# Expert weights in runs of 8 KB, and both blocks of a wide item through each unit of the output product

## Chip, cores and metric

One core of one Trainium2 chip runs the kernel. The metric is device time in microseconds (us).

## What is computed

The reference is one layer of a diffusion backbone over 256 latent tokens with a context prefix of 256, width 1024, all in fp32. A mixer (convolution branch, gated linear attention branch, merge gates, output projection) is followed by a mixture of experts: a router picks 4 of 32 experts for each token, and each expert is a clamped SwiGLU of width 1024. Only this second half is touched:

```
hid = h[rows] @ w1[e] + b1[e]                 # w1[e]: 1024 x 2048
x_glu = min(hid[:, ::2], 7);  x_lin = clip(hid[:, 1::2], -7, 7)
y = (x_glu * sigmoid(1.702 * x_glu) * (x_lin + 1)) @ w2[e] + b2[e]   # w2[e]: 1024 x 1024
acc[rows] += y * weight
```

Gate and linear columns of w1 alternate: column 2f is the gate and 2f+1 the linear part of hidden value f, and f is also a row of w2.

## The kernel before

The first 470 us are the mixer and the router; the rest is a loop over **items**. An item is one expert with up to 128 of its tokens. It has two blocks of 64 tokens, A and B. With these inputs there are 31 items. In 28 of them the tokens fit in block A (narrow); three are wide and use both blocks: items 2, 4 and 22, counted from 0. The table load of line 1182 runs once in an item (31 times), and the eight transposes of line 741 once in a block (34 blocks).

**Weights.** An item needs 12 MB, in 12 **units** of 1 MB, each an SBUF tile of 8 KB in every partition, filled by one DMA that SyncE issues (`item_weights`, line 863). Units 0 to 3 hold the left half of w1's columns (pair 0), each for two 128-row steps of the contraction (k); units 4 to 7 the right half (pair 1); units 8 to 11 w2, two row steps each. One DMA has 256 runs of 4 KB. There is one set of 12 tiles. SyncE refills a tile for the next item when TensorE has counted it used (`unit_used`, line 858), in order of units. Item 0's weights are loaded during the mixer, a few of them early (line 870).

**TensorE in an item** (`item_pe`, line 752): the product with w1, pair 0 and then pair 1, through `product` (line 714), each unit for [B, A] in turn; the scatter of block A of the item before (line 765; a narrow item makes it after the gather, line 785); eight 128x128 transposes for each block, which turn hid (tokens by columns) into columns by tokens and part gate from linear columns (`transpose_hid`, line 732: the stationary operand is every second fp32 of a 256-column piece of hid); the gather of the next item's tokens; then the product with w2. In a wide item this product is made for block B with all four units (line 791, without counting them used) and then for block A again with all four (line 794, each counted used). PSUM bank 7 takes A's output, bank 5 B's. In a wide item bank 7 is also block B's pair 1 of the next product, so that TensorE waits for `y_out[A]` ahead of pair 1 (line 761).

**The others.** ScalarE copies hid out of PSUM after each pair (line 1180 waits for `unit_used`), applies the sigmoid, copies the gathered tokens, and scales y (lines 1194, 1211). VectorE adds the bias, clamps and multiplies (`swiglu`, line 1574), and makes y's low part (`finish`, line 1613), which counts `y_out`. GpSimd has no part in the loop. The bias b1 is brought into the layout of the hidden columns once, by 16 transposes of `b1_rows` at line 447, whose stationary operand is every second fp32 too.

`hid_tile` and `place` map the 128-column pieces of hidden values to the order in which VectorE keeps them:

```
g, half = divmod(slot, 2)
return (NF // P) * (g // 2) + 2 * half + g % 2
```

Of the kernel before, what the change touches and what calls it, by code (L numbers as in the profile page):

```python
# [36 lines left out]
P = 128  # L37
# [18 lines left out]
def build(nc, x, c, ctx_tokens, c_ctx, w_ada, b_ada, g_mix_norm, w_in, w_dw, b_dw, g_conv_ln, b_conv_ln,  # L56
          w_conv_out, w_alpha, b_alpha, g_gla_norm, w_gla_out, w_out, g_ffn_norm, w_router, b_router,
          w_exp_in, b_exp_in, w_exp_out, b_exp_out, g_final, out, debug=None):

    _, SEQ, D = x.shape  # L60
    LCTX = ctx_tokens.shape[1]
    T = LCTX + SEQ
    KT = D // P
# [43 lines left out]
    late = ada(2) + ada(3) + ada(4) + ada(5)  # L107
# [6 lines left out]
    NSTREAM = len(stream)  # L114
    NRING = 3
    MOD_DVE = 5
    UK, UN = 2, 2 * NF
    UPP = KT // UK
    PAIRS = 2 * FF // UN
    UPI = UPP * (PAIRS + 1)  # L120
    JH = FF // P // 2


# [3 lines left out]
    def at(name, kb, shape, dt=F32):  # L127
        return nc.alloc_sbuf_tensor_at(name, list(shape), dt, offset=base + int(kb * KB))
# [19 lines left out]
    ident = small("ident", [P, P])  # L148
# [36 lines left out]
    b1_rows = at("b1_rows", 92, [E, 2 * FF])  # L185
# [35 lines left out]
    m = at("m", 152, [P, LAT_TT, D])  # L221
# [18 lines left out]
    blocks = rt("blocks", [P, ITEMS_OF_ONE, E])  # L240
# [5 lines left out]
    rankT = rt("rankT", [E, LAT_TT, P])  # L246
    probT = rt("probT", [E, LAT_TT, P])

    unit = [at(f"unit{n}", 8 * n if n < 6 else 100 + 8 * (n - 6), [P, UK, UN]) for n in range(UPI)]
# [18 lines left out]
    with stack:  # L268
        def sem(name):
            return stack.enter_context(nc.semaphore(name))  # L270
# [27 lines left out]
        unit_used, items_done = sem("unit_used"), sem("items_done")  # L298
        hid_out, ht_full, ht_out, y_out = both("hid_out"), both("hidT_full"), both("hidT_out"), both("y_out")
        glu_ok, sig_ok, hs_ok = both("glu_ok"), both("sig_ok"), both("hs_ok")  # L300
        xs_full, xs_out = sem("xs_full"), sem("xs_out")
# [28 lines left out]

            return eng.value_load(item_wide[0:1, bass.ds(i, 1)], min_val=0, max_val=1)

        def hid_tile(slot):


            g, half = divmod(slot, 2)
            return (NF // P) * (g // 2) + 2 * half + g % 2


        chunk_used = []  # L340
# [3 lines left out]
        def _(pe):  # L344
# [96 lines left out]
            b = d_open()  # L441
            for part in range(2):
                for slot in range(FF // P):
                    j = hid_tile(slot)
                    cols = b1_rows[:, j * 2 * P:(j + 1) * 2 * P].rearrange("e (m two) -> e two m", two=2)[:, part, :]
                    g = part * (FF // P) + slot
                    ins = pe.transpose(b[:, g * E:(g + 1) * E], cols, ident[0:E, 0:E])
            ins.then_inc(d_full, 1)
            pe.wait_ge(bias_in, 5 * 16)

# [260 lines left out]
            gather((1,), xs0_banks)  # L711
            pe.wait_ge(d_empty, nd[0])

            def product(i, n, blocks, dst, tokens_of, uses=True):

                for m in range(UPP):
                    w = unit[n * UPP + m]
                    pe.wait_ge(unit_landed[n * UPP + m], i * 16 + 32)  # L720
                    for kk in range(UK):
                        k = m * UK + kk
                        for blk in blocks:
                            for half in range(2):
                                ins = pe.matmul(dst[blk][half * HALF_P:(half + 1) * HALF_P, :], tokens_of(blk, k),  # L725
                                                w[:, kk, half * NF:(half + 1) * NF],
                                                start=(k == 0), stop=(k == KT - 1), skip_group_check=True)
                    if uses:
                        ins.then_inc(unit_used, 1)
                return ins  # L730

            def transpose_hid(i, blk):


                pe.wait_ge(hid_out[blk], i * 2 + 2)
                dst = bank[6:8] if blk == B else bank[4:6]
                for part in range(2):
                    for g in range(JH):
                        pair, jj = divmod(g, 2)
                        cols = hid[:, blk, pair, jj * 2 * P:(jj + 1) * 2 * P].rearrange("s (m two) -> s two m", two=2)[:, part, :]  # L740
                        ins = pe.transpose(dst[part][:, g * P:(g + 1) * P], cols, ident[:, :])  # L741
                    ins.then_inc(ht_full[blk], 1)

# [8 lines left out]
            def item_pe(i, blocks):  # L752

                wide = B in blocks

                pe.wait_ge(xs_out, i * 2 + 2)
                if wide:
                    pe.wait_ge(sc_out, i + 1)
                for n in range(PAIRS):
                    if wide and n == 1:  # L760
                        pe.wait_ge(y_out[A], i + 1)
                    product(i, n, blocks, {A: bank[4 + n], B: bank[6 + n]},
                            lambda blk, k: xs[:, k, blk * HALF_P:(blk + 1) * HALF_P])
# [23 lines left out]
                place = {hid_tile(slot): slot for slot in range(FF // P)}  # L787
                hs_of = lambda blk, k: hs[:, blk, place[k], :]
                if wide:
                    pe.wait_ge(hs_ok[B], i + 1)  # L790
                    product(i, PAIRS, [B], {B: bank[5]}, hs_of, uses=False).then_inc(yb_full, 1)
                pe.wait_ge(xs_out, i * 2 + 3)
                pe.wait_ge(hs_ok[A], i + 1)
                product(i, PAIRS, [A], {A: bank[7]}, hs_of)
# [26 lines left out]
        def _(sp):  # L821
# [26 lines left out]

            def item_weights(e, refill=None, again=False, order=range(UPI), ready={}):


                w1 = w_exp_in[0][bass.ds(e, 1)].rearrange("a (t p) n -> (a p) t n", p=P)
                w2 = w_exp_out[0][bass.ds(e, 1)].rearrange("a (t p) n -> (a p) t n", p=P)
                for n in order:
                    pair, m = divmod(n, UPP)
                    src = w1[:, m * UK:(m + 1) * UK, pair * UN:(pair + 1) * UN] if pair < PAIRS else w2[:, m * UK:(m + 1) * UK, :]
                    if refill is not None:
                        sp.wait_ge(unit_used, refill * UPI + (n + 1 - UPI))
                    if again:
                        sp.wait_ge(unit_landed[n], 16)  # L860
                    for gate in ready.get(n, ()):
                        sp.wait_ge(*gate)
                    sp.dma_start(unit[n][:, :, :], src).then_inc(unit_landed[n], 16)  # L863


            slot_free = lambda n: [chunk_used[max(c for c in range(NSTREAM) if c % NRING == n // 2)]]
# [136 lines left out]
        def _(act):  # L1003
# [679 lines left out]
```

## Time and profile before

| | us |
|---|---|
| median of 3 runs | 1447.25 (1446.67 to 1447.67) |
| the profiled execution's own time | 1445.85 |
| its span | 1444.1 |
| TensorE matmul busy | 1370.3 (95%) |
| VectorE / ScalarE busy | 445.6 (31%) / 350.2 (24%) |

The span is the time between the first and the last instruction in the trace; the profiled execution's own time lies 1.75 us above it. Busy shares are averages over stages with different limits. A matmul's duration in the trace includes its way through the array, so that it is longer than the distance between two starts. An fp32 product has two records for each matmul instruction of 512 columns; a transpose has one.

### The profile page before, as it was taken

To read this page: it belongs to the slowest core of one execution; us is meant where nothing else is said; L and a number is where in the kernel's file an instruction comes from. 1 tells how busy PE (TensorE), PEld (TensorE's weight loads), DVE (VectorE), ACT (ScalarE), POOL (GpSimd) and SP (SyncE) were. 2 spreads that over 40 slices of the span, in tenths; PEclk is the share of its full clock that TensorE was granted. 3 is DMA by queue.
4 is the path that set the end of the run, shared out by engine and by line. 5 is a ranking of instruction groups with operands and counts; after the bars stand their busy time and mean duration, and the time that the engine had idled before them with its cause. 6 is when DMAs were issued, how large, how long until landed. Compare 5 with 4: busy or idle time off the path is not lost.

```text
span 1444.1 us, 18715 instructions
## 1 busy us (share of the span) xinstructions
PE 1370.3 (95%) x6574; PEld 649.0 (45%) x6575; DVE 445.6 (31%) x930; ACT 350.2 (24%) x614; POOL 26.7 (2%) x72
## 2 busy tenths in 40 slices
PE   5999999999998899999999999999999999999995
PEld 2477644464434444444444443433344344445442
DVE  1116699983125212121212221212112121112113
ACT  3136601013011211222222222312222222223222
POOL 3000000001000000000000000000000000000001
PEclk9999999999999999999999999999999999999998
DMA  8433314441968996987999999999999999999994
GB/s 312 179 117 117 117 59 143 149 175 40 364 258 330 346 388 243 383 315 309 421 421 421 421 421 421 421 421 421 421 421 421 421 421 373 421 421 420 421 421 195
DMA packets 138777, 465.93 MB, mean 323 GB/s; under 512 B 8977, under 2 KB 9217, under 8 KB 138592
## 3 DMA queue, kind: packets, MB, share of 16 engines
q1 hardware_dynamic: 138752, 465.60, 81.2%
q8 instruction: 16, 0.26, 0.1%
q14 instruction: 9, 0.07, 0.0%
HBM read 464.52 MB, written 1.05 MB: 322 GB/s over the span
## 4 chain that ended last, share of the span: by engine, by line
PE 63%; SPq 19%; DMA 8%; DVE 3%; ACT 3%; issue 2%; POOL 0%; POOLq 0%; DVEq 0%; ACTq 0%
PE bank L725 30%; PE bank L370 19%; SPq L863 17%; DMA unit<-in_w_exp_in 7%; PE bank L680 5%; PE bank L591 2%; PE bank L741 2%; PE bank L398 1%; ACT hid L1182 1%; PE bank L531 1%; SPq L845 1%; PE bank L456 1%; PE bank L558 1%; PE bank L523 0%; DMA vec_rows<-in_b_ada 0%
## 5 line engine op out<-in xcount | busy, mean ns | idle before, releaser
L725 PE MATMUL bank<-unit,xs 128*64 128x512 f32 x2176 | 482.3, 596 | 22.6 <-DMA unit<-in_w_exp_in 17.4
L725 PEld LDWEIGHTS bank<-unit,xs 128*64 128x64 f32 x2176 | 152.9, 137 | 345.4 <-issue 287.8
L725 PE MATMUL bank<-unit,hs 128*64 128x512 f32 x1088 | 240.3, 595 | 0.0
L1584 DVE TENSOR_TENSOR swi<-bank,b1T 128x512 f32<-128x512 f32 x68 | 46.7, 687 | 428.5 <-PE bank L741 428.5
L725 PEld LDWEIGHTS bank<-unit,hs 128*64 128x64 f32 x1088 | 75.3, 137 | 148.5 <-issue 138.2
L1182 ACT ACTIVATE hid<-bank 128x512 f32<-128x512 f32 x68 | 40.0, 597 | 413.3 <-PE bank L725 413.3
L370 PE MATMUL bank<-weights,hT 128*128 128x512 f32 x320 | 137.7, 592 | 0.0
L680 PE MATMUL bank<-pick,h 128*128 128x128 f32 x1024 | 121.1, 277 | 1.8 <-DVE swi L1584 1.8
L680 PEld LDWEIGHTS bank<-pick,h 128*128 128x128 f32 x1024 | 118.3, 194 | 2.5 <-issue 2.3
L1325 DVE SCALAR_TENSOR_TENSOR yT_sq<-u,wdwT,yT_sq 128x256 f32<-128x256 f32 x240 | 116.4, 485 | 8.6
L1613 DVE SCALAR_TENSOR_TENSOR y_lo<-bank,slot_prob,y_hi 128x512 fp32r<-128x512 f32 x34 | 25.5, 751 | 242.4 <-ACT y_hi L1211 223.3
L370 PE MATMUL bank<-hT,weights 128*128 128x256 f32 (+1 forms) x384 | 99.1, 417 | 0.0
L370 PEld LDWEIGHTS bank<-weights,hT 128*128 128x128 f32 x320 | 60.6, 190 | 75.6 <-issue 75.6
L370 PEld LDWEIGHTS bank<-hT,weights 128*128 128x128 f32 x384 | 72.1, 190 | 30.3 <-issue 21.5
L1211 ACT ACTIVATE y_hi<-bank,slot_prob 128x512 fp32r<-128x512 f32 x31 | 21.3, 688 | 232.8 <-PE bank L725 232.8
L1164 ACT ACTIVATE xs<-bank 128x512 f32<-128x512 f32 x64 | 37.9, 597 | 55.5 <-PE bank L680 55.5
L741 PE MATMUL bank<-ident,hid 128*128 128x128 f32 x272 | 40.9, 295 | 3.1
L1182 ACT ACT_TABLE_LOAD x31 | 39.8, 1283 | 10.7 <-issue 10.7
L1187 ACT ACT_TABLE_LOAD x31 | 39.8, 1283 | 0.6
L741 PEld LDWEIGHTS bank<-ident,hid 128*128 128x128 f32 x272 | 35.0, 208 | 10.8 <-ACT hid L1182 10.8
L591 PE MATMUL bank<-y_hi,scatter 64*128 64x512 f32 x144 | 32.3, 443 | 1.7 <-DVE y_lo L1613 1.7
L370 PE MATMUL bank<-weights,mT 128*128 128x512 f32 x64 | 29.9, 622 | 2.2 <-issue 2.2
(272 smaller groups left out, 858.0 us busy)
## 6 DMA issues: line engine op xcount, KB each, us to landing
unit<-in_w_exp_in SPq DMA_DIRECT2D x248, 1024.0 KB, 17.3
unit<-in_w_exp_out SPq DMA_DIRECT2D x124, 1024.0 KB, 16.4
weights<-in_w_in SPq DMA_DIRECT2D x14, 2048.0 KB, 7.7
weights<-in_w_ada SPq DMA_DIRECT2D x12, 2048.0 KB, 10.2
weights<-in_w_gla_out SPq DMA_DIRECT2D x2, 2048.0 KB, 7.7
weights<-in_w_conv_out SPq DMA_DIRECT2D x2, 2048.0 KB, 14.7
weights<-in_w_out SPq DMA_DIRECT2D x2, 2048.0 KB, 10.9
b_ada_b<-in_b_ada SPq DMA_DIRECT2D x1, 2048.0 KB, 12.4
```

The costliest lines, as they stand in the source:

```text
L370: ins = pe.matmul(dst, lhs(k), rhs(k), start=(k == 0), stop=(k == KT - 1))
L591: ins = pe.matmul(bank[2 * t + half][:, :], scatter[rows, blk, t, :], part[rows, blk, :], start=first and part is y_hi, stop=last and part ...
L680: ins = pe.matmul(banks[half][:, kk * SLOTS:(kk + 1) * SLOTS], h2[:, t, k * P:(k + 1) * P], pick[:, t, :], start=(t == 0), stop=(t == LAT_ ...
L725: ins = pe.matmul(dst[blk][half * HALF_P:(half + 1) * HALF_P, :], tokens_of(blk, k), w[:, kk, half * NF:(half + 1) * NF], start=(k == 0), ...
L741: ins = pe.transpose(dst[part][:, g * P:(g + 1) * P], cols, ident[:, :])
L863: sp.dma_start(unit[n][:, :, :], src).then_inc(unit_landed[n], 16)
L1164: act.activation(xs[:, half * (KT // 2):(half + 1) * (KT // 2), :], banks[half][:, :].rearrange("p (k c) -> p k c", c=SLOTS), ACT.Copy).th ...
L1182: act.activation(hid[:, blk, n, :], bank[(6 if blk == B else 4) + n][:, :], ACT.Copy).then_inc(hid_out[blk], 1)
L1187: act.activation(sig[:, blk, :, :], swi[:, blk, 0, :, :], ACT.Sigmoid, scale=ALPHA).then_inc(sig_ok[blk], 1)
L1325: ins = dve.scalar_tensor_tensor(yv, rows(k), wdwT[:, ct, k:k + 1], yv, ALU.mult, ALU.add)
L1584: dve.tensor_tensor(dst, banks[part][:, :].rearrange("p (j c) -> p j c", c=HALF_P), b1, ALU.add).then_inc(ht_out[blk], 1)
L1613: dve.scalar_tensor_tensor(y_lo[:, blk, :], bank[5 if blk == B else 7][:, :], slot_prob[:, blk:blk + 1], y_hi[:, blk, :].bitcast(F32), ALU ...
```

## The change

- A unit of w1 is now one k step with all 2048 columns (units 0 to 7), so that each partition gets one run of 8 KB. A unit of w2 (8 to 11) has rows 256m + 2p and 256m + 2p + 1 side by side in partition p, again one run of 8 KB. A DMA has 128 runs.
- The hidden values must follow w2's new row order: a transpose now takes every fourth fp32 of a 512-column piece (`hid_cols`), for hid and for b1.
- The product with w1 takes pair 0 and pair 1 in turn within each unit for k = 0 to 5, and then pair 0 for k = 6, 7 and pair 1 for k = 6, 7. A new semaphore tells ScalarE when pair 0 is full.
- In a wide item the product with w2 takes B and then A through each unit, and counts the unit used after both.

```
-                    src = w1[:, m * UK:(m + 1) * UK, pair * UN:(pair + 1) * UN] if pair < PAIRS else w2[:, m * UK:(m + 1) * UK, :]
+                    src = w1[:, n, :] if n < KT else w2[:, n - KT, :]
...
-                w2 = w_exp_out[0][bass.ds(e, 1)].rearrange("a (t p) n -> (a p) t n", p=P)
+                w2 = w_exp_out[0][bass.ds(e, 1)].rearrange("a (m p r) n -> (a p) m (r n)", p=P, r=ROW2)
...
-                        cols = hid[:, blk, pair, jj * 2 * P:(jj + 1) * 2 * P].rearrange("s (m two) -> s two m", two=2)[:, part, :]
+                        cols = hid[:, blk, pair, :].rearrange("s (m four) -> s four m", four=4)[:, 2 * r + part, :]
...
+            def into_hidden(i, blocks):
+                banks = {A: bank[4:6], B: bank[6:8]}
+                late = KT - 2
+                order = [(k, n) for k in range(late) for n in range(PAIRS)] + [(k, n) for n in range(PAIRS) for k in range(late, KT)]
+                for k, n in order:
+                    if n == 0:
+                        pe.wait_ge(unit_landed[k], i * 16 + 32)
+                    for blk in blocks:
+                        if blk == B and (k, n) == (0, PAIRS - 1):
+                            pe.wait_ge(y_out[A], i + 1)
+                        ins = both_halves(banks[blk][n], xs[:, k, blk * HALF_P:(blk + 1) * HALF_P], unit[k][:, n * UN:(n + 1) * UN], k)
+                    if n == PAIRS - 1:
+                        ins.then_inc(unit_used, 1)
+                    elif k == KT - 1:
+                        ins.then_inc(pair0_full, 1)
+            def out_of_hidden(i, blocks):
+                for m in range(BLOCKS):
+                    pe.wait_ge(unit_landed[KT + m], i * 16 + 32)
+                    pair, half = divmod(m, 2)
+                    for blk in blocks:
+                        if m == 0:
+                            if blk == A:
+                                pe.wait_ge(xs_out, i * 2 + 3)
+                            pe.wait_ge(hs_ok[blk], i + 1)
+                        for r in range(ROW2):
+                            slot = 2 * (2 * pair + r) + half
+                            ins = both_halves(bank[5] if blk == B else bank[7], hs[:, blk, slot, :],
+                                              unit[KT + m][:, r * D:(r + 1) * D], m * ROW2 + r)
+                        if blk == B and m == BLOCKS - 1:
+                            ins.then_inc(yb_full, 1)
+                    ins.then_inc(unit_used, 1)
...
-                    act.wait_ge(unit_used, i * UPI + (n + 1) * UPP)
+                    act.wait_ge(*((pair0_full, i + 1) if n == 0 else (unit_used, i * UPI + KT)))
```

`both_halves` makes one k step for the two column halves of a bank.

## Rows read from the trace of the kernel before

**Rows 1.** the page: packets, and the GB/s line of its 40 slices
```profile
DMA packets 138777, 465.93 MB, mean 323 GB/s; under 512 B 8977, under 2 KB 9217, under 8 KB 138592
GB/s 312 179 117 117 117 59 143 149 175 40 364 258 330 346 388 243 383 315 309 421 421 421 421 421 421 421 421 421 421 421 421 421 421 373 421 421 420 421 421 195
```

**Rows 2.** windows: us, busy of each engine, granted clock, DMA share, GB/s
```profile
48.00:54.00 6.00, 6.00 (x19) 2.40 (x16) 0.00 (x0) 1.18 (x2) 0.00 (x0) 1.00 1.05 410
311.00:315.00 4.00, 4.00 (x23) 3.26 (x23) 3.96 (x10) 0.00 (x0) 0.00 (x0) 1.00 1.03 443
850.00:950.00 100.00, 96.43 (x512) 41.73 (x512) 19.95 (x43) 23.85 (x39) 0.00 (x0) 1.00 1.03 421
```

**Rows 3.** TensorE timeline, narrow item: start us, us, what, idle before
```profile
1232.60 13.90 PE L725 MATMUL bank<-unit,xs 128*64 128x512 f32 x64
1246.43 0.66 PE L749 MATMUL bank<-ident,weigh 128*128 128x128 f32 x4
...
1259.99 2.32 PE L725 MATMUL bank<-unit,xs 128*64 128x512 f32 x10
```

**Rows 4.** timeline, second wide item (of three), to the next item
```profile
612.12 27.64 PE L725 MATMUL bank<-unit,xs 128*64 128x512 f32 x128
...
640.83 1.99 PEld L741 LDWEIGHTS bank<-ident,hid 128*128 128x128 f32 x16 [0.37 <-ACT hid L1182]
...
643.60 3.83 PE L680 MATMUL bank<-pick,h 128*128 128x128 f32 x32 [0.59 <-DVE swi L1584]
...
647.80 13.95 PE L725 MATMUL bank<-unit,hs 128*64 128x512 f32 x64
...
662.82 13.95 PE L725 MATMUL bank<-unit,xs 128*64 128x512 f32 x64
```

**Rows 5.** windows, inside that wide item: transfers at rest
```profile
645.00:650.00 5.00, 5.00 (x36) 3.41 (x37) 4.16 (x8) 2.33 (x7) 0.00 (x0) 1.00 0.00 0
```

**Rows 6.** TensorE timeline, an item bound by transfers, up to third wide item
```profile
1139.06 1.94 PE L725 MATMUL bank<-unit,xs 128*64 128x512 f32 x8 [0.54 <-DMA unit<-in_w_exp_in]
1140.93 0.66 PE L749 MATMUL bank<-ident,weigh 128*128 128x128 f32 x4
...
1154.47 5.75 PE L725 MATMUL bank<-unit,xs 128*64 128x512 f32 x26
```

**Rows 7.** TensorE timeline, last item
```profile
1397.61 8.88 PE L725 MATMUL bank<-unit,xs 128*64 128x512 f32 x40
...
1413.94 0.66 PE L749 MATMUL bank<-ident,weigh 128*128 128x128 f32 x4
```

**Rows 8.** chain that ended last: a one-off product after item 7
```profile
745.20 3.63 PE bank L812 x8
```

**Rows 9.** weight loads of transposes (page: last two numbers busy us, mean ns)
```profile
L741 PEld LDWEIGHTS bank<-ident,hid 128*128 128x128 f32 x272 | 35.0, 208 | 10.8 <-ACT hid L1182 10.8
...
36.59 0.57 PEld L439 LDWEIGHTS bank<-ident,wdw_rows 31*128 31x128 f32 x8 [1.20 <-DMA b_rows<-in_b_exp_in]
37.08 1.99 PEld L447 LDWEIGHTS bank<-ident,b_rows 32*128 32x128 f32 x16
...
40.20 9.25 PE L456 MATMUL bank<-hT,a_lr_w 128*16 128x512 f32 x32 [0.99 <-DMA gla_g<-in_g_gla_norm]
```

**Rows 10.** VectorE copies out of PSUM: ns min/median/max, start, forms
```profile
L1265 DVE COPY b1T<-bank x1: 1000/1000/1000, 39.5 to 39.5; 128x512 f32<-128x512 f32 x1
...
L1347 DVE COPY ln_part<-bank x1: 692/692/692, 321.9 to 321.9; 128x512 f32<-128x512 f32 x1
...
L1461 DVE COPY logit_part<-bank x1: 425/425/425, 456.1 to 456.1; 128x256 f32<-128x256 f32 x1
```

**Rows 11.** VectorE timeline, second wide item
```profile
613.13 0.75 DVE L1613 SCALAR_TENSOR_TENSOR y_lo<-bank,slot_prob,y_hi 128x512 fp32r<-128x512 f32 x1 [7.31 <-ACT y_hi L1211]
...
648.27 0.69 DVE L1596 TENSOR_TENSOR hs<-swi,sig 128x512 f32<-128x512 f32 x1
...
655.66 0.75 DVE L1613 SCALAR_TENSOR_TENSOR y_lo<-bank,slot_prob,y_hi 128x512 fp32r<-128x512 f32 x1 [6.36 <-ACT y_hi L1194]
```

More of the change, by code:

```diff
@@ L116, in build @@
     MOD_DVE = 5
-    UK, UN = 2, 2 * NF
-    UPP = KT // UK
+    UN = 2 * NF
     PAIRS = 2 * FF // UN
-    UPI = UPP * (PAIRS + 1)
+    UW = PAIRS * UN
+    ROW2 = UW // D
+    BLOCKS = FF // (P * ROW2)
+    UPI = KT + BLOCKS
     JH = FF // P // 2
@@ L247, in build @@
     probT = rt("probT", [E, LAT_TT, P])
-    unit = [at(f"unit{n}", 8 * n if n < 6 else 100 + 8 * (n - 6), [P, UK, UN]) for n in range(UPI)]
+    unit = [at(f"unit{n}", 8 * n if n < 6 else 100 + 8 * (n - 6), [P, UW]) for n in range(UPI)]
     hid = at("hid", 164, [P, 2, PAIRS, NF])
@@ L297, in build @@
         unit_landed = [sem(f"unit_landed{n}") for n in range(UPI)]
-        unit_used, items_done = sem("unit_used"), sem("items_done")
+        unit_used, items_done, pair0_full = sem("unit_used"), sem("items_done"), sem("hid_pair0_full")
         hid_out, ht_full, ht_out, y_out = both("hid_out"), both("hidT_full"), both("hidT_out"), both("y_out")
@@ L331, in item_of, with hid_cols @@
             return eng.value_load(item_wide[0:1, bass.ds(i, 1)], min_val=0, max_val=1)
-        def hid_tile(slot):
+        def hid_cols(rows, slot, part):
             g, half = divmod(slot, 2)
-            return (NF // P) * (g // 2) + 2 * half + g % 2
+            pair, r = divmod(g, 2)
+            first = pair * UN + half * NF
+            return rows[:, first:first + NF].rearrange("s (m four) -> s four m", four=4)[:, 2 * r + part, :]
         chunk_used = []
@@ L443, in _ @@
                 for slot in range(FF // P):
-                    j = hid_tile(slot)
-                    cols = b1_rows[:, j * 2 * P:(j + 1) * 2 * P].rearrange("e (m two) -> e two m", two=2)[:, part, :]
                     g = part * (FF // P) + slot
-                    ins = pe.transpose(b[:, g * E:(g + 1) * E], cols, ident[0:E, 0:E])
+                    ins = pe.transpose(b[:, g * E:(g + 1) * E], hid_cols(b1_rows, slot, part), ident[0:E, 0:E])
             ins.then_inc(d_full, 1)
@@ L712, in _, with both_halves @@
             pe.wait_ge(d_empty, nd[0])
[L714 to L728, printed above, removed]
-                        ins.then_inc(unit_used, 1)
-                return ins
+            def both_halves(out, lhs, w, k):
+                for half in range(2):
+                    ins = pe.matmul(out[half * HALF_P:(half + 1) * HALF_P, :], lhs, w[:, half * NF:(half + 1) * NF],
+                                    start=(k == 0), stop=(k == KT - 1), skip_group_check=True)
+                return ins
@@ L738, in transpose_hid @@
                     for g in range(JH):
-                        pair, jj = divmod(g, 2)
-                        cols = hid[:, blk, pair, jj * 2 * P:(jj + 1) * 2 * P].rearrange("s (m two) -> s two m", two=2)[:, part, :]
+                        pair, r = divmod(g, 2)
+                        cols = hid[:, blk, pair, :].rearrange("s (m four) -> s four m", four=4)[:, 2 * r + part, :]
                         ins = pe.transpose(dst[part][:, g * P:(g + 1) * P], cols, ident[:, :])
@@ L758, in item_pe @@
                     pe.wait_ge(sc_out, i + 1)
[L759 to L763, printed above, removed]
+                into_hidden(i, blocks)
                 if wide:
@@ L785, in item_pe @@
                     scatter_block(A)
[L787 to L794, printed above, removed]
+                out_of_hidden(i, blocks)
                 if wide:
@@ L852, in item_weights @@
                 w1 = w_exp_in[0][bass.ds(e, 1)].rearrange("a (t p) n -> (a p) t n", p=P)
-                w2 = w_exp_out[0][bass.ds(e, 1)].rearrange("a (t p) n -> (a p) t n", p=P)
+                w2 = w_exp_out[0][bass.ds(e, 1)].rearrange("a (m p r) n -> (a p) m (r n)", p=P, r=ROW2)
                 for n in order:
-                    pair, m = divmod(n, UPP)
-                    src = w1[:, m * UK:(m + 1) * UK, pair * UN:(pair + 1) * UN] if pair < PAIRS else w2[:, m * UK:(m + 1) * UK, :]
+                    src = w1[:, n, :] if n < KT else w2[:, n - KT, :]
                     if refill is not None:
@@ L862, in item_weights @@
                         sp.wait_ge(*gate)
-                    sp.dma_start(unit[n][:, :, :], src).then_inc(unit_landed[n], 16)
+                    sp.dma_start(unit[n][:, :], src).then_inc(unit_landed[n], 16)
             slot_free = lambda n: [chunk_used[max(c for c in range(NSTREAM) if c % NRING == n // 2)]]
```

## The prediction, made before the changed kernel had run

> **What bounds the kernel now.** I read the page first: from slice 20 of 40 on, the transfers move 421 GB/s almost without a break [rows 1]. Windows give that rate over 100 us with DMA share 1.03, at a granted TensorE clock of 1.00, its upper level, 2.4 GHz [rows 2]. A unit of 1.0486 MB takes 2.491 us at 421 GB/s, an item of 12 units 29.89 us.
>
> The timeline of TensorE gives the other bound: a narrow item with its weights at hand takes 1259.99 - 1232.60 = 27.39 us, its w1 product 13.83 [rows 3], and a wide one 662.82 - 612.12 = 50.70 us [rows 4]. So narrow items are transfer-bound by 2.5 us each, once buffered weights are used up, and wide items are TensorE-bound by 21 us. In a wide item the transfers rest [rows 5], since block B's output product counts no unit used.
>
> Where they bind: from the second wide item (starts 612.12) to the third (1154.47 [rows 6]) pass 542.35 us. TensorE's own path there is 50.70 + 17 x 27.39 + 3.63 for a one-off product [rows 8] = 519.96, so 22.4 us are waits for weights; one such wait stands in rows 6. From 1154.47 to the last item lie one wide and seven narrow items, 1397.61 - 1154.47 = 243.1 against 50.7 + 191.7: 0.7 us of waits. The last item's w1 product takes 16.33 us for 13.83 [rows 7]: 2.5 us. In all **25.6 us of waits for weights** can be won, and no more; the rest of the loop is TensorE's path.
>
> **Part 1: the rate.** 16 engines at 410 GB/s with runs of 2 KB and at 421 with 4 KB [rows 2] are 79.9 and 155.7 ns for a run on one engine: 75.8 ns for each further 2 KB. So 8 KB take 307.3 ns: 427 GB/s, 2.458 us a unit, 29.5 us an item. Lower bound 421 (a loss I exclude: w1's 4 KB pieces 8 KB apart and w2's, which lie back to back, move at the same rate [rows 1], so the place of a run doesn't matter), upper bound 443, which the 16 KB runs of a broadcast bias show [rows 2]; I take 427, on the line through the two nearest. The packets line has 138777 - 138592 = 185 of 8 KB or more, so long runs are not cut up.
> The Trainium skill ("DMA: Bandwidth & Descriptors", Why small descriptors are slow) has about 3 cycles fixed for each packet, 131 against 259 for 4 and 8 KB; by that the rate would be 426 GB/s, much as the trace has it.
>
> **Part 2: releases in a wide item.** Before, w2's units come free 44.4, 46.2, 47.9 and 49.7 us after the item's start (35.7 to 647.80 [rows 4], 7 us for B, then one in 1.74). Now at 39.2, 42.7, 46.1 and 49.7. Four transfers after 44.4 last to 54.4; now the fourth ends at 52.1 and the next unit is free at 52.4. The transfer stream thus gains 2.0 us. Unit 7's landing is now followed by three quarter-units instead of two halves: 2.6 instead of 1.7 us, so 0.9 us lost at the end of a transfer-bound stretch, once.
> Covers: A's first product now comes 1.74 us after B's start (647.80), at 649.5; A's operand is ready at 648.27 + 0.69 = 648.96 [rows 11]. Cost nothing, cover 0.6 us; without it, the difference for each of three items. B's output: y_lo ended (656.41) 1.64 us after B's product (654.77); A's last piece lasts 1.74, cover 0.1, cost 0 to 0.1. At a wide item's start, bank 7 is needed at 1.72 us instead of 13.8; y_lo ends at 613.88, 1.76 after 612.12: 0.1 us. ScalarE's copy of pair 0 lies beside the 1.72 us or more of pair 1's last pieces. Together **0.3 us**. SyncE issues as many DMAs as before, each with half the runs, with a wait on `unit_used` each; nothing else is queued behind it in the loop. The POOL queue is not passed.
>
> **Part 3: the transposes.** This is the term that decides. Their stationary operand was every second fp32 (8 bytes apart), now every fourth (16 bytes). No row shows a weight load with that spacing, so I bound it. Contiguous loads start 61 ns apart (8 from 36.59 to 37.08); loads at 8 bytes 118 ns: (1.99 - 0.22) / 15 [rows 9], of only 32 moving columns, so the load itself sets the distance. Those of hid: (1.99 - 0.21) / 15 = 119 ns [rows 4, 9]. Lower bound: a load fetches one element at a time once it is not contiguous; then 16 bytes cost nothing more, 119 ns. Upper bound: it pays for each 16-byte piece, 32, 64 and then 128 of them: by the line through 61 and 118, 232 ns. VectorE's copies speak for the second: writes 64 bytes apart cost 1000 ns for 512 elements, contiguous 692, and 425 for 256 [rows 10], so 1.04 ns an element and 158 fixed contiguous, 1.64 an element when each lies in its own piece; 128 x 1.64 = 210. I take **225 ns, 106 more for each transpose**, between 210 and 232; both ends of 119 and 232 stay in the range.
> The Trainium skill has it both ways. "Advanced Engine Details and Errata" (SBUF Cachelines) wants two hits on a 16-byte line to absorb the latency; by that the new load is slow, as I sum it. "SBUF — State Buffer" (Door 1) adds that fp32 may be strided by 4 for free; by that it costs nothing, which is a rival below.
> Where it lies: a narrow item has 8 on TensorE's path ahead of the gather: 0.85 us, 27.39 to 28.24. VectorE's start is later by 0.4, its chain stays within cover. A wide item has 16: 1.7 us, less what TensorE waited there: issue of the loads ends near 642.75 and the gather begins at 643.60 [rows 4]: 0.9 us. The 16 at line 447: 1.7 us, less 1.0 in which TensorE waited for a weight's DMA [rows 9]: 0.7 us.
>
> **The sum.** To the second wide item: 0.7 + 3 x 0.85 + 0.9 + 0.1 = +4.3. From there to the third: TensorE's path 519.96 + 0.9 + 0.1 + 17 x 0.85 = 535.4; the transfers' path 542.35 - 2.0 - 188 units x 0.033 + 0.9 + 0.85 = 535.9. The later holds: -6.5. After: -3.2 + 1.0 + 8 x 0.85 = +4.6. In all **+2.4 us**. The profiled execution took 1445.85 us (1.4 below the median), which makes it 1448.2; against the median 1447.25 it is **1449.6 us**.
> So the gain on transfers is eaten by the transposes: late next is TensorE itself.
>
> **Rivals.**
> A. The 16-byte load costs no more than the 8-byte one. This is what "SBUF — State Buffer" of the Trainium skill would have. For: 118 ns may be one fetch an element. Against: VectorE's 1.64 ns. Then -2.0 - 6.2 + 0.9 + 0.3 - 3.2 = -10.2: 1437.0, down to 1430 at 440 GB/s. In between (150 to 180 ns, 30 to 60 more): 1440 to 1446.
> B. Slower: runs of 8 KB move no faster, or are cut to 4 KB. Then the transfers' path from wide item to wide item is 542.35 - 2.0 + 0.9 + 0.85 = 542.1, -0.3, and the sum 4.3 - 0.3 + 4.6 = +8.6: 1455.9. It decides below about 426 GB/s, where transfers set that stretch again. Against: 185 long packets, and the line through 410 and 421.
> C. The same side, less far: every 16-byte piece costs as on the line, 232 ns, 113 more. Then TensorE's path alone gives about +4: 1451.5.
> D. In a wide item A's operand comes late, since B's transposes delay VectorE by 0.4 us. At 0.6 us of cover, and TensorE itself 0.9 later, it needs another microsecond; 1 us in each of three items would be 1452.6.
>
> **The numbers.** About 0.2% (2.9 us) is what a measurement of this kernel can tell from no change. Forecast with C, 0.55: of these 0.3 within 0.2%, 0.17 slower, 0.08 faster. A 0.22 and in between 0.1, nearly all faster (0.3, the rest same). B 0.1 and D 0.03, slower. That makes faster 0.38, same 0.32, slower 0.30. The likeliest case's own range is 1445 to 1453; the range over the cases is 1435 to 1456, which leaves out the far part of A and the tail of B, some 0.15.
>
> **What would show it.** The weight loads of the hid transposes: 16 in a wide item spanning 3.6 us instead of 1.99, 8 in a narrow one 1.8 instead of 1.0; if they still span 1.99, part 3 is wrong. Narrow items with weights at hand 28.2 us apart; a TensorE that hardly waits for units. Windows between: 427 GB/s where transfers bind, less where TensorE holds them. First w2 DMA of a wide item 39.2 us after its start. Wide items: no wait ahead of A's first output piece. The prediction is wrong if the narrow period stays at 27.4, or if the saturated rate is 421 or over 435.

## The result, and the profile after

The changed kernel takes 1438.70 us (median of 8 runs, 1434.98 to 1443.03), the kernel before 1447.26 (8 runs on the same chips): a ratio of 0.9943, 95% interval 0.9929 to 0.9958, or 6.1 to 10.3 us less. The forecast was 1449.6. The profiled execution of after took 1440.84 us, 2.1 above its median, and that of before 1445.85, 1.4 below its own, so the two traces show only 5.0 us of the difference. A second trace of the same kernel (`changed_again`) took 1436.33.

The page of after, packets and GB/s in 40 slices, beside [rows 1]:

```profile
DMA packets 91161, 465.93 MB, mean 324 GB/s; under 512 B 8977, under 2 KB 9217, under 8 KB 43360
GB/s 313 180 117 117 117 59 126 166 175 20 366 272 335 330 383 273 357 339 289 396 427 427 428 427 427 428 427 427 428 427 427 428 427 370 400 428 428 427 428 183
```

47801 packets are now of 8 KB or more (91161 - 43360), where 185 were, and the plateau lies at 427 GB/s instead of 421. A window of 260 us in the stretch that transfers bind, beside the third of [rows 2], says the same:

```profile
870.00:1130.00 260.00, 247.73 (x1330) 110.93 (x1328) 52.52 (x108) 63.86 (x108) 0.00 (x0) 1.00 1.01 427
```

TensorE's timeline, from the start of a narrow item with its weights at hand to the start of the next, beside [rows 3]:

```profile
1229.95 13.90 PE L719 MATMUL bank<-unit,xs 128*64 128x512 f32 x64
...
1257.33 13.90 PE L719 MATMUL bank<-unit,xs 128*64 128x512 f32 x64
```

It takes 27.38 us, where 28.24 was forecast and before had 27.39. The weight loads say why. They are first the page's row for all of hid's transposes (its last two numbers: busy us, mean ns), then the timelines of the loads in a wide and in a narrow item and of those of b1, beside [rows 4, 9]:

```profile
L769 PEld LDWEIGHTS bank<-ident,hid 128*128 128x128 f32 x272 | 35.1, 210 | 10.8 <-ACT hid L1198 10.8
```

```profile
642.36 2.01 PEld L769 LDWEIGHTS bank<-ident,hid 128*128 128x128 f32 x16 [0.36 <-ACT hid L1198]
...
1217.17 1.04 PEld L769 LDWEIGHTS bank<-ident,hid 128*128 128x128 f32 x8 [0.34 <-ACT hid L1198]
...
37.62 2.00 PEld L449 LDWEIGHTS bank<-ident,b_rows 32*128 32x128 f32 x16
```

One load lasts 210 ns on the mean, 208 before; 16 of them span 2.01 us, 1.99 before. A stationary operand of every fourth fp32 loads as fast as one of every second.

TensorE around the second wide item, to the next item, beside [rows 4]:

```profile
613.50 27.79 PE L719 MATMUL bank<-unit,xs 128*64 128x512 f32 x128
...
649.34 13.95 PE L719 MATMUL bank<-unit,hs 128*64 128x512 f32 x64
663.23 0.50 PE L593 MATMUL bank<-y_hi,scatter 64*128 64x512 f32 x2
...
664.02 0.40 PE L593 MATMUL bank<-y_lo,scatter 64*128 64x512 f32 x2
...
665.04 13.95 PE L719 MATMUL bank<-unit,xs 128*64 128x512 f32 x64 [0.62 <-issue]
```

The item takes 665.04 - 613.50 = 51.54 us (the others 51.57 and 51.53), where before had 50.70. The new thing is the last row's 0.62 us of idle time, for which the trace names nothing but issue, between the scatter and the next item's first product. VectorE's timeline holds what the scatter needs, the low part of y, beside [rows 11]:

```profile
614.52 0.75 DVE L1629 SCALAR_TENSOR_TENSOR y_lo<-bank,slot_prob,y_hi 128x512 fp32r<-128x512 f32 x1 [7.32 <-ACT y_hi L1227]
...
649.81 0.69 DVE L1612 TENSOR_TENSOR hs<-swi,sig 128x512 f32<-128x512 f32 x1
...
662.35 0.75 DVE L1629 SCALAR_TENSOR_TENSOR y_lo<-bank,slot_prob,y_hi 128x512 fp32r<-128x512 f32 x1 [11.51 <-ACT y_hi L1210]
```

Block B's y_lo ends at 663.10, 0.13 us before the first product of its scatter. Before, it had been there at 656.41, 5.3 us ahead of that product (TensorE's timeline has it at 661.69), while A's output product still ran:

```profile
661.69 0.51 PE L591 MATMUL bank<-y_hi,scatter 64*128 64x512 f32 x2
```

The stretch that transfers bind runs up to the third wide item (starts 1150.99), beside [rows 6]; then the last item's w1 product, beside [rows 7]:

```profile
1132.25 1.08 PE L719 MATMUL bank<-unit,xs 128*64 128x512 f32 x4 [0.25 <-DMA unit<-in_w_exp_in]
1134.70 2.79 PE L719 MATMUL bank<-unit,xs 128*64 128x512 f32 x12 [1.38 <-DMA unit<-in_w_exp_in]
...
1150.99 1.46 PE L719 MATMUL bank<-unit,xs 128*64 128x512 f32 x6
...
1394.23 11.33 PE L719 MATMUL bank<-unit,xs 128*64 128x512 f32 x52
1406.22 2.80 PE L719 MATMUL bank<-unit,xs 128*64 128x512 f32 x12 [0.66 <-DMA unit<-in_w_exp_in]
1408.95 0.66 PE L777 MATMUL bank<-ident,weigh 128*128 128x128 f32 x4
```

TensorE still waits for units, now ahead of the last three quarter-units (1.38 us) where it had been two halves. The page's row for all w1 products has 13.6 us of idle time that a unit's landing ended (17.4 before):

```profile
L719 PE MATMUL bank<-unit,xs 128*64 128x512 f32 x2176 | 478.6, 595 | 20.6 <-DMA unit<-in_w_exp_in 13.6
```

**Where the time went**, by the starts of the items in the two traces:

| | before | after | difference |
|---|---|---|---|
| to the second wide item | 612.12 | 613.50 | +1.38 |
| second to third wide item | 542.35 | 537.49 | -4.86 |
| third wide item itself | 50.69 | 51.53 | +0.84 |
| the seven narrow items after it | 192.45 | 191.71 | -0.74 |
| last item's w1 product | 16.33 | 14.72 | -1.61 |

Together -5.0. In the second trace of after, the stretch between the wide items was 535.81, or 6.54 less than before; it has the same wide items (51.59, 51.52, 51.53).

Part of this spread is TensorE's clock. Item 1 takes 29.12 us in the first trace of after and 27.43 in the second. In the first, the granted clock stood at 0.50, the lower level (1.2 GHz), in this window; in the second it was 1.00 (2.4 GHz) through the whole item:

```profile
507.00:509.00 2.00, 2.00 (x8) 0.61 (x6) 0.57 (x2) 0.00 (x0) 0.00 (x0) 0.50 0.98 410
```

```profile
504.00:531.00 27.00, 26.89 (x148) 12.58 (x150) 5.17 (x11) 5.13 (x10) 0.00 (x0) 1.00 1.01 424
```

Such a fall lasts 3.41 us and costs 1.7. Eight of the twelve traces have one to three of them, at different items, two have longer ones and two have none. TensorE had been idle for 3.62 us before the first one, but the second trace idled 2.71 us there without a fall and has one in item 8, amid full work; why it comes is open. So a sum from one pair of traces is good to about 2 us.

### The profile page after: what moved, and what is told of

It reads as the page before. It is cut to its first block, busy times and chain, and to the rows that moved or that the text cites. A ratio compares the mean times of both kernels' runs of the same rounds, so it can differ in the third digit from the quotient of the medians.

```text
span 1439.0 us, 18681 instructions
## 1 busy us (share of the span) xinstructions
PE 1367.0 (95%) x6574; PEld 651.7 (45%) x6575; DVE 446.0 (31%) x930; ACT 350.2 (24%) x614; POOL 26.7 (2%) x72
## 2 busy tenths in 40 slices
DMA packets 91161, 465.93 MB, mean 324 GB/s; under 512 B 8977, under 2 KB 9217, under 8 KB 43360
## 4 chain that ended last, share of the span: by engine, by line
PE 72%; DMA 17%; ACT 3%; DVE 3%; SPq 2%; issue 1%; POOL 0%; POOLq 0%; DVEq 0%; ACTq 0%
PE bank L719 38%; PE bank L374 19%; DMA unit<-in_w_exp_in 16%; PE bank L682 6%; PE bank L593 2%; PE bank L769 2%; PE bank L402 1%; ACT hid L1198 1%; SPq L862 1%; PE bank L533 1%; PE bank L458 1%; PE bank L560 1%; SPq L879 1%; PE bank L525 0%; ACT L1094 0%
## 5 line engine op out<-in xcount | busy, mean ns | idle before, releaser
L719 PE MATMUL bank<-unit,xs 128*64 128x512 f32 x2176 | 478.6, 595 | 20.6 <-DMA unit<-in_w_exp_in 13.6
## 6 DMA issues: line engine op xcount, KB each, us to landing
unit<-in_w_exp_in SPq DMA_DIRECT2D x248, 1024.0 KB, 17.4
```

Source lines behind the costliest of these rows:

```text
L719: ins = pe.matmul(out[half * HALF_P:(half + 1) * HALF_P, :], lhs, w[:, half * NF:(half + 1) * NF], start=(k == 0), stop=(k == KT - 1), ski ...
```

## The experiments

The theory after the result: the 8 KB runs carry all of the gain, the longer step in the transposes is free, and the new order in a wide item costs 0.7 us in each of them. Rivals: the order gives the gain through earlier releases; or it is the new layout and unit order, not the run length, that helps; or the spacing of the loads does cost, hidden somewhere. The ratios of all runs are against the kernel before, on the same chip.

**The runs of 8 KB alone.** The output product in a wide item goes back to B with all units and then A:

```
-                for m in range(BLOCKS):
-                    pe.wait_ge(unit_landed[KT + m], i * 16 + 32)
-                    for blk in blocks:
+                for blk in blocks:
+                    for m in range(BLOCKS):
+                        pe.wait_ge(unit_landed[KT + m], i * 16 + 32)
...
-                    ins.then_inc(unit_used, 1)
+                        if blk == A:
+                            ins.then_inc(unit_used, 1)
```

> The changed kernel with the old order of the output product in wide items (block B with all four units, then block A, units counted in A's pass). Theory: the 8 KB runs carry the whole gain, and the new order costs 0.85 us in each wide item (0.7 of it since TensorE's sequencer waits for y_out[B] until A's last piece is done and cannot run ahead through the loop's end) and gives back little, since the transfers soon catch up with the releases. Then a wide item falls from 51.55 to 50.85 us (the 0.15 at bank 7 stays), transfer-bound items stay at 29.43, and the whole is 0 to 2 us faster than the changed kernel, ratio to before 0.993 to 0.9945. Rival: the early release carries part of the gain, 2.0 us for each wide item after which transfers bind (two of them): then this kernel is 2 to 4 us slower than the changed one, ratio 0.996 to 0.998.

Measured: 1437.83 us (6 runs), ratio 0.9941, 0.9927 to 0.9955. The whole gain is there without the new order of the output product. Its wide items take 50.84 to 50.86 us, 0.7 less than those of after. Here is TensorE at the end of the second one, where the idle time of 0.62 us is gone:

```profile
661.12 0.40 PE L593 MATMUL bank<-y_lo,scatter 64*128 64x512 f32 x2
661.46 1.08 PE L719 MATMUL bank<-unit,xs 128*64 128x512 f32 x4
```

Second to third wide item takes 534.86, 2.6 us less than in after's first trace and 1.0 less than in its second.

**The new order alone**, on the kernel before, with its 4 KB runs:

```
+                for m in range(UPP):
+                    n = PAIRS * UPP + m
+                    pe.wait_ge(unit_landed[n], i * 16 + 32)
+                    for blk in blocks:
...
+                        if blk == B and m == UPP - 1:
+                            ins.then_inc(yb_full, 1)
+                    ins.then_inc(unit_used, 1)
```

> The kernel before with nothing but the new order of the output product in wide items (B and A through each unit). Theory: within 0.1% of the kernel before, wide items 50.70 plus 0.7 us, transfer-bound items 29.89, and the stretch from the second to the third wide item shorter by at most 1 us. Rival (the forecast's part 2): the stretch is shorter by 2.0 us and the wide items are at most 0.1 longer, so 2 to 3 us faster in all.

Measured: 1448.57 us (12 runs), ratio 1.0008, 0.9996 to 1.0021: no gain from the order. Its wide items take 51.37 to 51.43, 0.7 more than before, and its stretch between wide items 544.82 for 542.35, where at most 1 us less was expected. About 1.0 of these 2.5 lies in three single items that took 30.15 to 30.31 us where their neighbours take 29.89. I put that down to the execution and not to the order, but there is one trace alone.

**Run length against layout.** The changed kernel, with each unit filled by two DMAs of half its columns, hence 4 KB runs:

```
-                    sp.dma_start(unit[n][:, :], src).then_inc(unit_landed[n], 16)
+                    for c in (slice(0, UN), slice(UN, UW)):
+                        sp.dma_start(unit[n][:, c], src[:, c]).then_inc(unit_landed[n], 16)
```

> The changed kernel with every unit loaded by two DMAs of 128 runs of 4 KB instead of one of 128 runs of 8 KB; tiles, layout in memory and orders as in the changed kernel. Theory (the length of a run sets the rate, not the layout of the weights in memory): transfer-bound items go back from 29.43 to 29.9 us, GB/s from 427 to 421, and the whole is 5 to 8 us slower than the changed kernel, so ratio 0.998 to 1.001. Rival (the place in memory, one unbroken MB for each unit, carries the rate): 427 GB/s and 29.4 us stay, ratio 0.994.

Measured: 1451.49 us (12 runs), ratio 1.0030, 1.0018 to 1.0042. The window over the stretch that transfers bind, as in after above:

```profile
870.00:1130.00 260.00, 245.26 (x1300) 108.94 (x1296) 51.39 (x104) 63.05 (x108) 0.00 (x0) 0.99 1.03 420
```

420 GB/s and items of 29.95 us: the rate goes with the run's length. These DMAs are also half as large and twice as many, but before has 421 with DMAs of 1 MB in 4 KB runs, so their size does not account for it. The median is 12.8 us above the changed kernel's, where 5 to 8 were expected. In the traces 7.3 of their 11.0 us lie between the wide items, 2.0 in the seven narrow items after the third and 1.7 behind the start of the last item, where units are waited for again. So with 4 KB runs the rest of the change is no gain; how much of the loss against before the doubled number of DMAs makes, no run separates.

**The step of the transposes**, from both sides. Each of these two kernels takes other columns of hid in the transposes, so the hidden values come out mixed up and the output isn't the reference's; the work is the same in number and size. With every eighth fp32 (32 bytes):

```
-    cols = hid[:, blk, pair, :].rearrange("s (m four) -> s four m", four=4)[:, 2 * r + part, :]
+    cols = hid[:, blk, :, :].rearrange("s n (m e) -> s (n m) e", e=8)[:, :, 2 * g + part]
```

> The changed kernel with the transposes of hid reading every eighth fp32 (32 bytes apart) instead of every fourth; the hidden values are thereby mixed up, so this part of the computation is changed and the amount of work is not. Theory now (a load that is not contiguous costs the same for each element, whatever the distance): loads stay 119 ns apart, 16 of them span 1.99 us in a wide item, narrow items 27.38 us. Rival (each 16-byte piece costs, but a distance of exactly 16 bytes is still spared): 16 loads span 3.4 to 3.8 us, narrow items 28.2 to 28.3.

and contiguous:

```
+    cols = hid[:, blk, pair, (2 * r + part) * P:(2 * r + part + 1) * P]
```

> The changed kernel with the transposes of hid reading 128 fp32 in a row; the hidden values are thereby mixed up, so this part of the computation is changed and the amount of work is not. Both theories: with 128 moving columns the matmul sets the distance, 109 ns as in the other contiguous transposes, 8 of them 0.09 us shorter, narrow items 27.29 us instead of 27.38. If the distance between bytes had no part at all, 27.38 would stay.

One run each: 1436.59 us and 1438.90 (before, on this chip, 1446.26). The page's rows for the loads, of the 32 byte kernel and then of the contiguous one:

```profile
L769 PEld LDWEIGHTS bank<-ident,hid 128*128 128x128 f32 x272 | 32.7, 194 | 10.8 <-ACT hid L1198 10.8
```

```profile
L769 PEld LDWEIGHTS bank<-ident,hid 128*128 128x128 f32 x272 | 29.2, 140 | 10.9 <-ACT hid L1198 10.9
```

So 140 ns contiguous, 208 at 8 bytes, 210 at 16 and 194 at 32. The eight loads of a narrow item span 0.86, 1.03, 1.04 and 0.97 us, and the narrow item takes 27.25, 27.39, 27.38 and 27.31. The price is paid once, for not being contiguous: it is 0.13 us in a narrow item. The distance adds nothing: from 8 to 16 bytes, where I had 0.85 us for a narrow item, there is no difference. The transposes of b1, which have 32 moving columns only, say the same with 2.00 us for 16 loads against 1.99. The narrow items at 32 bytes were expected at 27.38 and came out 0.07 shorter.

**Does TensorE's wait for B's output cost the 0.7 us?** Here B is two units ahead of A at the end, so that B's product is done 3.5 us before A's instead of 1.7:

```
-                for m in range(BLOCKS):
+                for m, blk in [(0, B), (0, A), (1, B), (1, A), (2, B), (3, B), (2, A), (3, A)]:
```

> The changed kernel, but in wide items the last two units of the output product are taken B, B, A, A, so that B's output is done 3.5 us ahead of A's end instead of 1.74. Theory (the 0.7 us at the end of a wide item is the wait for y_out[B], which holds up the sequencer): wide items fall from 51.55 to 50.85 us, the pause in front of the next item from 1.0 to 0.35 us, 2 us faster in all, less up to 0.5 for the unit that comes free 1.7 us later. Rival (the pause is the cost of the longer code of the new loop, such as instruction fetch): wide items stay at 51.5.

Measured: 1434.38 us (6 runs), ratio 0.9914, 0.9895 to 0.9933. VectorE and TensorE at the end of the second wide item:

```profile
662.17 0.75 DVE L1632 SCALAR_TENSOR_TENSOR y_lo<-bank,slot_prob,y_hi 128x512 fp32r<-128x512 f32 x1 [9.79 <-ACT y_hi L1213]
```

```profile
665.57 0.39 PE L593 MATMUL bank<-y_lo,scatter 64*128 64x512 f32 x2
665.89 1.51 PE L719 MATMUL bank<-unit,xs 128*64 128x512 f32 x6
```

y_lo ends at 662.92, some 1.2 us ahead of the scatter, no idle time stands ahead of the next item, and the wide items take 50.85 to 50.87. That ties the 0.69 us to the margin between B's output and the end of A's product. I read it so: in after, TensorE's sequencer stood at the wait for `y_out[B]` until 663.10, with A's product ending at nearly the same moment, and what follows could not be issued ahead. The rival in the expectation, the longer code of the new loop, would have left the wide items at 51.5. This kernel has the lowest median of all I ran, and its whole interval lies below 1. Its one profiled execution was its slowest (1440.79): the clock fell twice, for 6.83 us each, and the stretch between the wide items took 536.16. That it is faster than the changed kernel is likely by the medians (4.3 us) but they were timed on different chips, and the intervals of the two ratios meet (0.9929 and 0.9933).

**The order of w1's last units, with B two ahead and without.** All of k = 0 to 7 with both pairs in turn, instead of pair 0 first in the last two:

```
-                late = KT - 2
+                late = KT
```

> As b_two_ahead, and the product with w1 takes pair 0 and pair 1 in turn for all eight k steps, instead of pair 0 for k = 6, 7 and then pair 1. Theory (the new order leaves 2.6 us of product after the last unit's landing instead of 1.7): the start of the third wide item moves 0.9 us earlier against b_two_ahead, nothing else; ScalarE's copy of pair 0 now ends 0.2 us ahead of the product's end and costs nothing. Rival: the copy of pair 1 waits behind that of pair 0 and the transposes start later by 0.1 to 0.6 us in each item, so that narrow items with weights at hand go from 27.38 to 27.5 or 28.0 and the whole is slower by 2 us or more.

> The changed kernel once more, as it is, to stand on the same chip beside the next two. Ratio to before 0.993 to 0.996.

> The changed kernel with the old order of the output product in wide items, once more. Theory (the new order costs 0.7 us in each of three wide items and 1.9 us in the transfers between the second and the third): 3 to 4 us faster than the changed kernel on the same chip, ratio to before 0.991 to 0.993; stretch from the second to the third wide item 535 us against 537.5. Rival (the order makes no difference that lasts, and the stretch's 2.6 us were chance): within 1 us of the changed kernel, the stretch at 537.

> runs_only, and the product with w1 takes pair 0 and pair 1 in turn for all eight k steps. Theory (0.9 us less product after the last landing of a transfer-bound stretch): the stretch from the second to the third wide item 534.0 instead of 534.9 us, narrow items with weights at hand 27.38, the rest as runs_only; 0 to 1 us faster in all. Rival (ScalarE's copy of pair 0 now holds up that of pair 1): narrow items 27.5 us or more, 2 us slower in all.

Measured, six runs each, the last three on one chip:

| | median us | ratio | 95% |
|---|---|---|---|
| B two ahead, strict order | 1436.93 | 0.9919 | 0.9901 to 0.9937 |
| changed kernel again | 1438.85 | 0.9950 | 0.9936 to 0.9964 |
| 8 KB runs alone, again | 1438.44 | 0.9947 | 0.9931 to 0.9962 |
| 8 KB runs alone, strict order | 1436.61 | 0.9936 | 0.9920 to 0.9952 |

The stretches between the wide items are, in the same order, 534.35, 535.81, 534.83 and 534.80 us. The 8 KB runs alone were expected 3 to 4 us below the changed kernel; by the medians it is 0.4, with the intervals one over the other. That expectation was too high: the two wide items outside the stretch give 2 x 0.69 = 1.4, the stretch 1.0 in this pair of traces, and the spread of the runs is as large. Nor can the medians rank the strict order: with B two ahead it stands 2.6 us higher (on another chip), in the 8 KB runs alone 1.8 lower, and both pairs of intervals overlap. Its narrow items keep 27.37 us, so ScalarE's copies hold nothing up in it, which was the rival. TensorE's timeline of the last items before the third wide one, of the 8 KB runs alone and then with the strict order:

```profile
1132.26 2.79 PE L719 MATMUL bank<-unit,xs 128*64 128x512 f32 x12 [1.38 <-DMA unit<-in_w_exp_in]
...
1148.54 1.89 PE L719 MATMUL bank<-unit,xs 128*64 128x512 f32 x8
```

```profile
1131.69 1.94 PE L719 MATMUL bank<-unit,xs 128*64 128x512 f32 x8 [0.51 <-DMA unit<-in_w_exp_in]
...
1147.10 3.33 PE L719 MATMUL bank<-unit,xs 128*64 128x512 f32 x14
```

In the strict order 15.41 us pass from the end of the wait for the last unit to the next item, otherwise 16.28: the last landing is followed by 0.87 us less of work, as the count of quarter-units has it (two instead of three). Yet the stretch as a whole is 0.03 us shorter, where 0.9 was expected, since in this trace the last unit landed 0.84 later. That delay does not come from the order: it is there already when the four w2 transfers of the second wide item land (second landing 53.25 us after the item's start against 52.45), and SyncE had issued them at the same times in both (44.83 and 46.55 us after it). So the strict order takes 0.86 us off the stretch's end, in this trace and in the one with B two ahead; in the whole kernel's time it is too small to be told.

## Why the prediction was wrong, point by point

**What bounds the kernel**: right for the kernel before. For the changed one I had expected "a TensorE that hardly waits for units" and TensorE itself as the next limit. With cheap transposes transfers still bind up to the third wide item and at the last one: 13.6 us of waits for units are left.

**Part 1, the rate**: right. 427 GB/s, 2.458 us a unit and 29.5 an item were forecast, from the line through runs of 2 and 4 KB; the window shows 427 and the items 29.43. `halves` ties it to the run's length. Rival B (no faster rate) fell with that. The 426 GB/s worked out from the Trainium skill's page ("DMA: Bandwidth & Descriptors", Why small descriptors are slow) agrees as well.

**Part 3, the price of a weight load with a 16-byte step**: the step that failed. I took a load every 225 ns, 106 more than before for each transpose; it is 0 (16 loads in 2.01 us for 1.99, 119 ns apart as before). All of the forecast's +0.7, +0.85 in each narrow item and +0.9 in a wide one rests on it, and so does the sentence that the gain is eaten by the transposes. The sum had +4.3 us up to the second wide item, -6.5 to the third and +4.6 after it; the traces have +1.4, -4.9 (-6.5 in the second trace of after) and -1.5. The middle term came out near in part by luck: transfers bind there in my sum too, by 0.5 us, so that the dear transposes hardly entered it, and their 0.85 stood against 2.0 for releases that brought nothing.

Of the two bounds I chose the upper one because of VectorE's writes 64 bytes apart [rows 10]. That was another engine, a write, and another distance, while the lower bound had weight loads on its side: contiguous against 8 bytes [rows 9]. Two distances give no slope when the step between them may be a single one, and `step32` shows that it is: beyond 8 bytes the load gets no dearer. On the trace's own rows both bounds stood open, and the forecast should have held both cases equal instead of giving the upper one 0.55.

The Trainium skill says in "SBUF — State Buffer" (Door 1) that fp32 may be strided by 4 for free. The trace agrees in part: 16 bytes cost no more than 8 (210 and 208 ns), but both cost more than contiguous (140 ns), so the stride is not free, and at 32 bytes (194 ns) nothing is added either. The Trainium skill's "Advanced Engine Details and Errata" (SBUF Cachelines), by which two hits on a 16-byte line are needed, is not borne out for these weight loads: at 16 and at 32 bytes no line is hit twice, and nothing is lost against 8.

**Part 2, the releases**: wrong in size, on both sides. w2's units do come free earlier: SyncE's timeline has the first of their four DMAs at 653.17, 39.7 us after the item's start (39.2 forecast). But the stream gains nothing from it. SyncE's timelines, of after and then of the 8 KB runs alone:

```profile
653.17 10.63 SPq L879 DMA_DIRECT2D unit<-in_w_exp_out  x4
667.15 12.34 SPq L879 DMA_DIRECT2D unit<-in_w_exp_in  x8
687.66 5.48 SPq L879 DMA_DIRECT2D unit<-in_w_exp_out  x4
```

```profile
655.42 5.48 SPq L879 DMA_DIRECT2D unit<-in_w_exp_out  x4
663.58 12.34 SPq L879 DMA_DIRECT2D unit<-in_w_exp_in  x8
684.09 5.48 SPq L879 DMA_DIRECT2D unit<-in_w_exp_out  x4
```

The four DMAs go out over 10.63 us instead of 5.48, one every 3.4 us, while a transfer takes 2.46; so each runs almost alone. The windows at this place, and where the next item's w2 units are due, of after and then of the 8 KB runs alone (last number GB/s):

```profile
660.00:665.00 5.00, 4.42 (x24) 1.55 (x20) 1.50 (x2) 1.96 (x3) 0.00 (x0) 1.00 0.84 279
665.00:670.00 5.00, 4.96 (x24) 1.84 (x26) 1.22 (x4) 0.70 (x1) 0.00 (x0) 1.00 0.77 297
685.00:690.00 5.00, 5.00 (x28) 1.77 (x26) 0.43 (x1) 0.12 (x1) 0.00 (x0) 1.00 0.92 354
690.00:695.00 5.00, 5.00 (x26) 1.62 (x24) 0.75 (x1) 1.93 (x2) 0.00 (x0) 1.00 0.77 272
```

```profile
660.00:665.00 5.00, 5.00 (x28) 1.96 (x28) 1.88 (x5) 1.97 (x2) 0.00 (x0) 1.00 1.02 431
665.00:670.00 5.00, 5.00 (x26) 1.67 (x24) 0.00 (x0) 0.00 (x0) 0.00 (x0) 1.00 1.00 423
685.00:690.00 5.00, 5.00 (x26) 1.72 (x24) 0.09 (x1) 0.69 (x1) 0.00 (x0) 1.00 0.99 413
690.00:695.00 5.00, 5.00 (x26) 1.67 (x24) 1.79 (x5) 1.28 (x1) 0.00 (x0) 1.00 1.03 434
```

The later start at 655.42 runs without a gap. The earlier one at 653.17 has gaps at 660 to 670, as the units come free more slowly than they are filled, and the next only at 667.15. At 687.66, when the next item's first w2 unit comes free, the stream has all but caught up again: the last w1 unit lands at 689.75. My working compared when the fourth transfer ends, and left out that a stream which is ahead by one set of tiles has to stop and wait for TensorE at the next release too.

What came of it shows when the fourth of these next w2 units lands. From there on a unit lands every 2.453 us in the last four traces of the table (2.492 before) up to unit 7 of the item ahead of the third wide one, 176 units later. Times in us from the second wide item's start; the last two columns are the time from that unit 7 to the third wide item's start, and the whole:

| | first w2 DMA of the next item | fourth one landed | end | stretch |
|---|---|---|---|---|
| before | 73.34 | 88.38 | 15.45 | 542.35 |
| after | 74.16 | 89.44 | 16.33 | 537.49 |
| changed kernel again | 74.15 | 87.78 | 16.31 | 535.81 |
| 8 KB runs alone | 73.49 | 86.82 | 16.32 | 534.86 |
| 8 KB runs alone, again | 73.50 | 86.79 | 16.32 | 534.83 |

So the stretch's -4.9 us are -6.8 for the rate, +1.1 for a later stream and +0.9 for the three quarter-units behind the last landing (0.9 forecast). The 2.6 and 1.0 us that the stretch is longer with the early release lie wholly in the fourth landing. TensorE's 0.69 us is the delay of the w2 DMAs (74.16 for 73.49). The rest is how the stream starts again after a rest, and that differs from one execution to the next with the same issue times: in after 5.83 us pass between the last landing before that release and the first one behind it, in its second trace 2.48. Why, stays open. No trace has the 2.0 us that the early release was to bring.

**Part 2, the covers**: three were sized well. There is no wait ahead of A's first output piece; ScalarE's copy of pair 0 holds nothing up (narrow items 27.38 us); and bank 7, forecast at 0.1, fits the 0.15 by which the w1 product of a wide item is longer (27.79 for 27.64; wide items 50.85 in `runs_only`, 50.70 before), though no run isolates it. The fourth, "B's output: cover 0.1, cost 0 to 0.1", was 0.69 in each wide item. I compared ends and forgot that a wait which is met just as the work ahead of it ends may also cost the time in which nothing behind it has been issued.

**Rival A**, given 0.22, is what happened: its 1437.0 stands against 1438.7. Its mechanism, a load step that costs nothing, is shown by three kernels; its size was 1.7 us too far on the side of a gain. That this is so little is in part luck, as its terms erred both ways. Corrected by the runs, its sum of -10.2 loses the 2.0 of early releases, pays up to 3 x 0.69 for the wait for B's output, and gains 0.8, since 188 units give 7.0 instead of 6.2 (29.88 to 29.43 for 12): -10.2 + 2.0 + 2.1 - 0.8 = -6.9, inside the measured 6.1 to 10.3. Rival C fell with part 3. Rival D did not happen: A's operand was ready at 650.50, 1.16 after B's product began, inside the 1.74 of B's first piece.

## What to carry to other kernels

When a cost that the trace doesn't show decides the sum, go by rows of the same engine and the same kind of access before those of another engine, and if the bounds stay apart let the forecast say so. An earlier release of a buffer is worth something only as long as the stream that it feeds does not catch up with the releases behind it: follow the stream to its next release. When two products are interleaved, look at what is waited for right after the last of them: finish the one whose result is needed next with a margin for the chain behind it (here 3.5 us was enough and 1.7 was not).

## What was unexpected of the hardware

- An fp32 weight load of 128 columns lasts 140 ns contiguous (`step4`) and 194 to 210 at a distance of 8, 16 or 32 bytes; the one of 32 bytes was the shortest of these three.
- A TensorE wait that ended just as the work before it ended (0.13 us ahead of the scatter) went with idle time with nothing but issue, a little later: 0.62 us in the row, 0.69 in the period of the item. With a margin of 1.2 us it was gone.
- A stream of 1 MB DMAs that had caught up with its releases moved 272 to 354 GB/s in the windows above, against 413 to 434 where it never rested. At 660 to 670 us the issues alone set this, 1 MB every 3.4 us; at 690 to 695 three or four DMAs were out and it was still 272.
- TensorE's granted clock fell to 0.50 for 3.41 us in eight of the twelve traces, at different items and also amid full work, and each fall added 1.7 us to its item.
